# An SSD and attention step on 8 cores: one load, one square and the order of a last scan are moved

### What is the reference?

```python
proj = u @ in_w                       # z, x, B, C, dt
xbc = silu(conv_b + sum(xpad[:, k:k + L] * conv_w[k] for k in range(4)))
dt = softplus(dt_raw + dt_bias); A = -exp(A_log)
acum = cumsum(dt * A)                 # in each chunk of 128 tokens
y_diag = einsum('bclsgr,bcsgrp->bclgrp', (C B^T) * exp(acum_l - acum_s), x * dt)
y_off = einsum('bclgn,cbgrpn->bclgrp', C, h_in) * exp(acum)
h = h * exp(acum_end) + states        # from chunk to chunk
y = (y_diag + y_off + x * d_skip) * silu(z)
yg = yg * rsqrt(mean(yg * yg) + eps) * norm_w     # by group of 512 channels
out = yg @ out_w
```

### Which lines change?

Three things move; nothing is computed otherwise.

- SyncE issues the load of column tile 6 (the first of group 1) in front of its wait for the cumulative sums, and no longer in unit 0 of group 0.
- In groups 0 to 2 ScalarE squares the last tile of the group not at the end of the scan, but in the next group's lead, behind the copy of column item ("c", g, 2, 0).
- In the last scan VectorE takes the rows and adds the state first, then makes mean and norm of the tile before, and then `spread` of the unit after next. In the other scans the order stays.

```diff
             load_columns(5)
+            load_columns(6)
 
             sp.wait_ge(q["ac_ready"], 1)
...
                     if g + 1 < NG and u == 0:
-                        for f in range(3):
+                        for f in range(0 if g else 1, 3):
                             load_columns((g + 1) * CF + f)
...
+                    if g and it == ("c", g, 2, 0):
+                        square_y(g * NY - 1)
                     if g and it == ("c", g, 2, 1):
                         take_y(g * NY - 2)
                         smooth(g * CF)
...
-                    if u >= SPARSE:
+                    if u >= SPARSE and not (u == NU - 1 and g < NG - 1):
                         square_y(g * NY + tile_of(u))
...
+            def add_state(n):
+
+                g, u = divmod(n, NU)
+                dve.wait_ge(q["st_full"], n + 1)
+                dve.wait_ge(q["faded"], n + 1)
+                state, ready = (hS, "hS_ready") if u == 0 else (hT, "hT_ready")
+                dve.tensor_tensor(state[:, :], state[:, :], bank[:, 7, :], ALU.add).then_inc(q[ready], 1)
...
-                    if u > SPARSE:
-                        mean_y(g * NY + tile_of(u) - 1)
-                    if u + 2 < NU:
-                        spread(n + 2)
-                    if u > SPARSE:
-                        norm_y(g * NY + tile_of(u) - 1)
-                    if u >= SPARSE:
-                        take_rows(n)
-
-                    dve.wait_ge(q["st_full"], n + 1)
-                    dve.wait_ge(q["faded"], n + 1)
-                    state, ready = (hS, "hS_ready") if u == 0 else (hT, "hT_ready")
-                    dve.tensor_tensor(state[:, :], state[:, :], bank[:, 7, :], ALU.add).then_inc(q[ready], 1)
+                    if g == NG - 1:
+                        if u >= SPARSE:
+                            take_rows(n)
+                        add_state(n)
+                        if u > SPARSE:
+                            mean_y(g * NY + tile_of(u) - 1)
+                            norm_y(g * NY + tile_of(u) - 1)
+                        if u + 2 < NU:
+                            spread(n + 2)
+                    else:
+                        if u > SPARSE:
+                            mean_y(g * NY + tile_of(u) - 1)
+                        if u + 2 < NU:
+                            spread(n + 2)
+                        if u > SPARSE:
+                            norm_y(g * NY + tile_of(u) - 1)
+                        if u >= SPARSE:
+                            take_rows(n)
+                        add_state(n)
```

### Where does the old version spend its time?

How to read it: one execution, slowest core, us unless ns; L and a number is a source line. 1 busy time by engine, 2 the same in 40 slices (tenths; PEclk the granted TensorE clock), 3 DMA queues, 4 the chain that set the end, 5 groups by cost and what they waited for, 6 DMA issues and landing times.

```text
span 1208.9 us, 16028 instructions; the slowest of 8 cores (1188.7 to 1208.9 us)
## 1 busy us (share of the span) xinstructions
PE 1137.6 (94%) x6066; PEld 915.1 (76%) x6066; DVE 718.2 (59%) x1144; ACT 554.5 (46%) x1166; POOL 243.8 (20%) x216
## 2 busy tenths in 40 slices
PE   4998999899998999989996999999999999989988
PEld 4887778897788977988674788886777666659854
DVE  6485367882688835886477521143445579966623
ACT  6253465344654356453554511142254458765522
POOL 0100255103550035500563000000002124210000
PEclk9999999999999999999886888999999999999999
DMA  8102142511215122140329611253213345471220
GB/s 250 47 33 82 25 77 48 161 53 34 78 40 176 35 49 77 36 148 1 65 44 262 165 53 53 87 164 125 97 59 126 128 163 195 157 249 60 60 80 19
DMA packets 63630, 116.67 MB, mean 97 GB/s; under 512 B 25562, under 2 KB 47522, under 8 KB 59458
## 3 DMA queue, kind: packets, MB, share of 16 engines
q1 hardware_dynamic: 63554, 115.65, 32.2%
HBM read 102.27 MB, written 13.36 MB: 96 GB/s over the span
## 4 chain that ended last, share of the span: by engine, by line
PE 49%; DMA 3%; DVE 3%; issue 2%; ACT 1%; SPq 1%; POOL 0%; DVEq 0%; ACTq 0%; POOLq 0%
PE bank L559 11%; PE bank L561 11%; PE bank L560 11%; PE bank L848 2%; PE bank L960 2%; DMA scratch_yT<-yT 1%; PE bank L806 1%; DMA wr<-in_wblk 1%; PE bank L2052 1%; PE bank L2054 1%; PE bank L2053 1%; PE bank L945 1%; PE bank L2075 1%; PE bank L2077 1%; PE bank L2076 1%
## 5 line engine op out<-in xcount | busy, mean ns | idle before, releaser
L2052 PE MATMUL bank<-uH,wxh 128*128 128x344 f32 x536 | 178.1, 332 | 17.0 <-ACT raw L1582 15.1
L2053 PE MATMUL bank<-uL,wxh 128*128 128x344 f32 x536 | 173.5, 324 | 0.0
L2054 PE MATMUL bank<-uH,wxl 128*128 128x344 f32 x536 | 173.4, 324 | 0.0
L1497 POOL TENSOR_TENSOR mix<-mix,cbm 128x1024 f32<-128x1024 f32 (+2 forms) x36 | 62.0, 1723 | 334.9 <-ACT mix L1663 334.9
L2052 PEld LDWEIGHTS bank<-uH,wxh 128*128 128x128 f32 x536 | 103.0, 192 | 20.8 <-ACT raw L1582 17.8
L2053 PEld LDWEIGHTS bank<-uL,wxh 128*128 128x128 f32 x536 | 102.9, 192 | 0.8 <-issue 0.7
L2054 PEld LDWEIGHTS bank<-uH,wxl 128*128 128x128 f32 x536 | 102.8, 192 | 0.0
L1832 DVE SCALAR_TENSOR_TENSOR xbc<-raw,cw,xbc 128x1035 f32<-128x1035 f32 x72 | 93.4, 1298 | 2.5
L550 DVE SCALAR_TENSOR_TENSOR wl<-wr,gk,wh 128x512 fp32r<-128x512 f32 x120 | 81.1, 745 | 10.7 <-ACT wh L539 10.4
L559 PE MATMUL bank<-wh,yh 128*128 128x512 f32 (+1 forms) x192 | 81.6, 425 | 5.9 <-DVE wl L547 5.9
L1857 DVE TENSOR_TENSOR cbm<-bank,tri 128x128 f32<-128x128 f32 (+2 forms) x36 | 8.9, 247 | 123.3 <-ACT btok L1655 123.3
(11 more groups left out here) (306 smaller groups left out, 2629.8 us busy)
## 6 DMA issues: line engine op xcount, KB each, us to landing
wr<-in_wblk SPq DMA_DIRECT2D x21, 2048.0 KB, 10.9
wx<-in_win SPq DMA_DIRECT2D x24, 512.0 KB, 4.7
mix<-scratch_acum SPq DMA_DIRECT2D x20, 512.0 KB, 4.3
wz<-in_wz SPq DMA_DIRECT2D x4, 2048.0 KB, 11.1
scratch_yT<-yT SPq DMA_DIRECT2D x20, 256.0 KB, 4.6
yin<-scratch_yT SPq DMA_DIRECT2D x10, 512.0 KB, 4.4
h<-in_xr SPq DMA_DIRECT2D x5, 512.0 KB, 5.8
scratch_h<-h SPq DMA_DIRECT2D x5, 512.0 KB
```

The source lines that it names most:

```text
L1497: pool.tensor_tensor(mv, mv, over(cbm[0:r, n % 2, 0:w], r, HG, w), ALU.mult).then_inc(q["m_ready"], 1)
L2052: pe.matmul(to, wxh[:, n % 3, k, :], high, start=(k == 0), stop=False)
L2053: pe.matmul(to, wxh[:, n % 3, k, :], low, start=False, stop=False)
L2054: last = pe.matmul(to, wxl[:, n % 3, k, :], high, start=False, stop=(k == KT - 1))
```

### What were the times without the change?

| what | value |
|---|---|
| time, median of 3 runs | 1212.86 us (1196.93 to 1226.52) |
| the profiled execution | 1210.72 us, span of its slowest core 1208.9 us |
| TensorE (PE) busy | 1137.6 us, 94% of the span |
| VectorE (DVE) busy | 718.2 us, 59% |
| ScalarE (ACT) busy | 554.5 us, 46% |
| GpSimd (POOL) busy | 243.8 us, 20% |
| the chain that ended last | PE 49%, DMA 3%, DVE 3%, issue 2%, ACT 1% |

### Faster or slower?

New time over old: 0.9872, so faster.

The changed kernel takes 1198.95 us (median of 20 runs, 1187.76 to 1320.39) against 1212.74 us before (median of 20). The ratio is 0.9872, with a 95% interval of 0.9849 to 0.9896. The profiled execution took 1199.59 us; its slowest core spans 1197.8 us, TensorE is busy 1138.3 us of it (95%), VectorE 723.0 us and ScalarE 554.4 us. On the slowest core of either profile TensorE's busy time is the same within 0.7 us (1137.6 us before), while its idle time, the span less the busy time, fell from 71.3 to 59.5 us.

The account below looks back on a forecast made before the run. The prediction took TensorE, busy 94% of the span, as the bound, so only its idle time counts. Squares 13.5 - 2, last scan 4 and load 1 sum to 16.5 us off 1212.9: about 1196 us, range 1178 to 1211.

Parts of the forecast that it names:

- the load of column tile 6: SyncE's load for group 1: TensorE's one wait for `wxl`, 1.8 us, may be this tile's; 1 us gained.
- five waits of TensorE: Waits for ScalarE's bank copies, 14.7 us in all; three group boundaries counted at 3.3 us each.
- the one wait for `wxl` of 1.8 us: TensorE's wait that the forecast said may be column 6's, counted as 1 us gained.
- The squares: Leads of groups 1 to 3: first copy before ScalarE's square removes TensorE's wait; 3 x 4.5 = 13.5 us, less 2.
- the 1.2 us of slow matmuls: After each 3.3 us wait, TensorE's matmuls take 0.49 instead of 0.32 us for about 2.7 us; estimated cost 1.2 us.
- took off 2 us: Given back from the squares' gain: ScalarE's next Silu waits for VectorE's second convolution, which starts no earlier.
- The last scan: Rows and state first on VectorE: 4 us back of TensorE's waits for y and hT, 7.3 and 3.3 us.
- The sum: All gains together: 13.5 - 2 + 4 + 1 = 16.5 us of 1212.9.
- The way to slower: Late cbm and xdt delay GpSimd's weighing 2 us in nine units, VectorE cancels lead gains: 1231 us; over 2% slower 0.03.

### Why the forecast time was met, and which of its steps failed

**The main cause of the 13.8 us is the load of column tile 6, which the forecast had at 1 us.** With that load alone moved in front of the wait for the sums the kernel took 1205.39 instead of 1212.49 us, half of the gain, and the first scan started 6.6 us earlier. Before, ScalarE stood still for 7.40 us at the rounding of that tile until its load had landed, and held up the bank copies behind it; TensorE waited 4.30 us for the copies and then ran 5.8 us at a granted clock of 0.50, which cost some 2.6 us more.

**The forecast asked one hop too few.** It read five waits of TensorE for ScalarE's bank copies, 14.7 us in all, and gave three of 3.3 us to the squares. The longest of the five, 4.3 us, stood in the same row, and it belonged to the load: TensorE's releaser was a copy, the copy's was the rounding ahead of it on the same engine, and the rounding's was a DMA. For the load the forecast took the one wait for `wxl` of 1.8 us instead; this wait is still there in the changed kernel and with the load alone, at a column tile of group 0.

**The squares, forecast at 13.5 us less 2, gave about 2 us.** The mechanism was half right: the wait of 3.3 us for the bank copy shrank to 0.5 us at each group's start. But in its place came a wait of 1.9 us for the low part of column tile 4, and behind it the clock fell to 0.50 again. In the changed kernel (core 7, windows as in the page's columns PE, PEld, DVE, ACT, POOL, granted clock) the stretch behind that wait reads:

```profile
230.40:231.50 1.10, 1.10 (x7) 1.10 (x8) 1.06 (x2) 1.10 (x2) 0.00 (x0) 0.95 0.40 54
231.60:234.70 3.10, 3.10 (x12) 3.10 (x12) 3.03 (x5) 3.10 (x2) 0.00 (x0) 0.50 0.67 107
```

In the kernel before (core 6) the slow stretch behind the wait of 3.3 us was as long:

```profile
224.10:227.50 3.40, 3.40 (x13) 3.40 (x13) 3.29 (x6) 1.64 (x2) 0.00 (x0) 0.50 1.06 405
```

So in this lead the 1.2 us of slow matmuls that the forecast counted as won came back behind the new wait. In the 24 leads of the eight cores such a slow stretch stood at the wait in 20 before and in 13 after, so it was won in some. Of the idle time only 3.3 - 0.5 - 1.9 = 0.9 us was won. A group became 0.7 us shorter (147.0 to 146.3 us), and with the squares alone the kernel took 1210.91 instead of 1212.49 us. The forecast did see that VectorE's convolutions would not start earlier and took off 2 us, but it followed them only to ScalarE's next Silu. The step that failed is that it did not follow VectorE's chain on, from the gate over the norm and two convolutions to the low part of tile 4, which TensorE needs for its next weights. That this chain was the cause was tried: with the low part of tile 4 made in front of the second convolution, on top of the whole change, a group fell to 144.05 us, the kernel took about 7 us less than the changed kernel (1181.01 us against 1187.76 to 1189.65 us in its four fastest runs), and in the lead read TensorE ran through at a granted clock of 1.00.

On the clock the Trainium skill, "TensorE: Matmul & The Clock Gate", section "Part 1: The HAM clock gate", says that the throttled state is the default and that activity releases it, with levels of 1.2 and 2.4 GHz. The traces of these leads agree on the two levels: a granted clock of 0.50 behind most of these waits and 1.00 in the stretches away from them, with matmuls of 344 columns starting 0.29 and 0.158 us apart.

**The last scan, forecast at 4 us, was about right in size, but not by the waits that the forecast named.** With its order alone changed that stretch took 84.75 us, within the whole change 86.5 us; the three kernels with the old order took 87.5 to 88.95 us, which makes 1 to 4 us. It did not give the waits for `y` back: those for `hT` went and that for the first output weights fell from 4.8 to 2.8 us, while the waits for `y` grew from 7.0 to 10.8 us, since the norm now stands behind the rows of the next unit.

**The sum, 16.5 us forecast and 13.8 us measured, met by luck, because two errors took each other back**: some 6 us too little for the load, some 9 us too much for the squares. The way to slower that the forecast named came true by half: VectorE, behind in its convolutions, did take most of the gain of the leads back, but the later `spread` did not hold up GpSimd's weighing, as TensorE's wait for the weighed matrix was 1.6 us in one place before and after. Not all of the 13.8 us is accounted for. On the cores whose mean granted clock was above 0.965 the median span over all runs fell by 7.2 us with the load alone, 2.25 us with the squares alone and 1.85 us with the last scan alone, 11.3 us together, and by 10.7 us with all three. The slowest core gained 3 us more, and which part gave them no run shows.

### What carries over to other kernels?

A wait for an engine that works in order is only the first hop: look at what that engine itself stood still for just before, as here a copy was late because a rounding ahead of it waited 7.4 us for a DMA. When a wait of the busiest engine is to be taken away, list all that it needs next and when each of them is ready, since the gain goes only as far as the next one (here 0.7 of 4.5 us). And where a load stands behind a wait that has nothing to do with it, try it in front; here that was worth 7 us.

### What did the runs show of the hardware?

Short waits were dearer than they look: after 4.3 us of idle time 20 matmuls ran at a granted clock of 0.50, which cost another 2.6 us. The length of the wait alone did not set that cost. Where a slow stretch followed, it was nearly the same behind 3.3 us and behind 1.9 us of waiting, 3.4 and 3.1 us in the two leads shown. But it stood at only 20 of the 24 waits of 3.3 us in the kernel before and at 13 of the 24 waits of 1.9 us in the changed kernel, and in the kernel with the earlier low part at none of five waits of 1.1 to 3.4 us. What decides it these runs do not show.
